# ScalarE's function tables loaded by hand, ahead of each stage's waits, in a two-layer recurrent decoder step on 8 cores

## What was changed

A new class keeps a list of the functions that each stage uses, in ScalarE's order, in the first of the two builds, and in the second picks the sets: at each place the set that holds the most functions ahead without a break. `table(...)` stands at the head of each stage, ahead of its waits, and writes a load only where the set held is another one.

```diff
+class Tables:
+    SETS = {"silu_and_others": ("silu", "tanh"), "natural_log_exp_and_others": ("exp", "ln"), "exp_and_others": ("exp", "tanh"),
+            "sqrt_and_others": ("sqrt",), "sigmoid_and_others": ("sigmoid", "tanh")}
+    def __init__(self, counts, engine):
+        self.counts, self.engine, self.held, self.n = counts, engine, None, 0
+        if not counts.final:
+            counts.functions = []
+        else:
+            self.plan = self.runs(counts.functions)
+    def runs(self, functions):
+        out = []
+        while len(out) < len(functions):
+            best = max(self.SETS, key=lambda s: self.run(s, functions[len(out):]))
+            out += [best] * self.run(best, functions[len(out):])
+        return out
+    def run(self, name, functions):
+        n = 0
+        while n < len(functions) and functions[n] in self.SETS[name]:
+            n += 1
+        return n
+    def load(self, n):
+        if self.counts.final and n < len(self.plan) and self.held != self.plan[n]:
+            self.engine.preload_act_table_set(self.plan[n])
+            self.held = self.plan[n]
+    def need(self, *functions):
+        self.load(self.n)
+        if not self.counts.final:
+            self.counts.functions += functions
+        self.n += len(functions)
...
             A = nc.scalar
+            tables = Tables(counts, A)
+            table = tables.need
...
             def root(ps, w, u):
                 samples = u == 1 and ps == (1 if w else 0)
+                table("ln", "exp")
...
                     elif st == "seg":
+                        table("exp")
                         act.wait_ge(*p_seg.at(ps, m))
...
                     elif st == "z":
+                        table("silu")
                         act.wait_ge(*p_z.at(ps, m))
...
                     elif st == "pg":
+                        table("sigmoid")
                         act.wait_ge(*p_pg.at(ps, layer, u, c))
...
                     elif st == "g":
+                        table("silu")
                         act.wait_ge(*p_g.at(ps, h))
...
                     elif st == "f":
+                        table("tanh")
                         act.wait_ge(*p_f.at(ps, h))
...
                     elif st == "fs":
+                        table("silu", "tanh")
                         act.wait_ge(*p_f.at("s", h))
...
                     elif st == "ln":
+                        table("ln")
                         act.wait_ge(*a_f.at(ps, h))
```

More of the change, by code:

```diff
@@ L1459, in branch_a @@
                     if st == "dt":
+                        table("exp", "ln")
                         act.wait_ge(*d_dt.at(ps, 0))
@@ L1553, in branch_a @@
                     elif st == "sq":
+                        table("sqrt")
                         act.wait_ge(*d_aa.at(ps, c))
```

## The computation

```python
D_MODEL, SEQ, D_B, H_C, EPS = 1024, 2048, 1024, 16, 1e-6
def rmsnorm(x, w):
    return x * lax.rsqrt(jnp.mean(x * x, axis=-1, keepdims=True) + EPS) * w
def per_layer_embed(h, p, w_proj, w_gate):
    return h + jax.nn.sigmoid(h @ w_gate) * (p @ w_proj)
# layer 0, branch a (RG-LRU): conv4, then
    r, gi = jax.nn.sigmoid(...), jax.nn.sigmoid(...)
    log_a = -LRU_C * r * jax.nn.softplus(-lam)
    a = jnp.exp(log_a)
    u = jnp.sqrt(-jnp.expm1(2.0 * log_a)) * (gi * x)     # h[t] = a[t] h[t-1] + u[t]
    a_out = h * jax.nn.silu(a_gate)
# layer 0, branch b (Mamba-2, chunks of 128): silu after conv4, dt = softplus(...)
    wts = cb * jnp.exp(seg) * dtc                        # y_diag, y_off, state
    y = (y + b_d * bx) * jax.nn.silu(b_z); yg = y * rsqrt(mean(y * y) + EPS)
    h = h + concat(a_out, b_out) @ w_out; h = per_layer_embed(h, ...)
# layer 1 (HGRN2), 16 heads of 128
    q, fx, v, gate = split(rmsnorm(h, w) @ w_in)
    g = jnp.logaddexp(jnp.log(lb), jnp.log1p(-lb) + jax.nn.log_sigmoid(fx))
    k = (1.0 - lb) * jax.nn.sigmoid(-fx)
    # chunks: exp of cumulative sums of g on q and k, a state per head
    o = o * rsqrt(mean(o * o) + EPS) * c_norm_w * jax.nn.silu(gate)
    h = h + o @ w_out; h = per_layer_embed(h, ...)
```

## The kernel as it stood

| | |
|---|---|
| time, median of 3 | 1785.01 us (1784.3 to 1785.54) |
| the profiled execution's own time | 1784.62 us |
| its span on the slowest core (core 1) | 1783.6 us |
| spans of the eight cores | 1765.8 to 1783.6 us |
| mean granted TensorE clock of a core | 0.947 to 0.957 |
| PE busy | 1552.0 us (87%) |
| VectorE busy | 1247.6 us (70%) |
| ScalarE busy | 1171.6 us (66%) |
| chain that ended last | PE 57%, DVE 15%, issue 10%, ACT 9%, DMA 6% |

### One profiled run, no edit

How to read it: one execution, slowest core, us unless ns; L and a number is a source line. 1 busy time by engine, 2 the same in 40 slices (tenths; PEclk the granted TensorE clock), 3 DMA queues, 4 the chain that set the end, 5 groups by cost and what they waited for, 6 DMA issues and landing times.

```text
span 1783.6 us, 32360 instructions; the slowest of 8 cores (1765.8 to 1783.6 us)
## 1 busy us (share of the span) xinstructions
PE 1552.0 (87%) x10970; PEld 859.8 (48%) x10970; DVE 1247.6 (70%) x1912; ACT 1171.6 (66%) x1808; POOL 308.2 (17%) x265
## 2 busy tenths in 40 slices
PE   5999798899899998779699988979888889988598
PEld 4444354444555555435344445544554555555345
DVE  4566568836888768836678868856677786777656
ACT  3788648826787657825488747755678774578433
POOL 1000000002342243300265700010111111111100
PEclk8999899989999999979899999989999999999699
DMA  9222720265584555635626371044866575856413
GB/s 191 36 37 41 125 45 5 34 87 74 75 116 62 92 77 100 119 120 107 138 73 125 89 130 25 1 80 53 129 123 127 119 141 120 110 124 151 114 28 111
DMA packets 230869, 162.97 MB, mean 91 GB/s; under 512 B 8547, under 2 KB 222863, under 8 KB 230646
## 3 DMA queue, kind: packets, MB, share of 16 engines
q0 software_dynamic: 114448, 80.26, 33.7%
q1 hardware_dynamic: 116262, 80.66, 16.7%
HBM read 205.65 MB, written 35.82 MB: 135 GB/s over the span
## 4 chain that ended last, share of the span: by engine, by line
PE 57%; DVE 15%; issue 10%; ACT 9%; DMA 6%; POOL 2%; SPq 1%; DVEq 0%; ACTq 0%; POOLq 0%
PE pb L788 18%; PE pb L1098 7%; PE pb L958 6%; PE pb L1141 6%; PE pb L1262 4%; PE pb L1045 2%; DMA wb<-ab_w_out 2%; PE pb L777 2%; DVE c_U L2336 2%; DVE c_B L2274 2%; DVE hs_lm L2296 1%; DVE c_At L2315 1%; ACT hs_S L1785 1%; DVE xnT L1891 1%; PE pb L902 1%
## 5 line engine op out<-in xcount | busy, mean ns | idle before, releaser
L788 PE MATMUL pb<-xnT,wb 128*128 128x512 bf16 x2432 | 559.3, 384 | 17.6 <-DVE xnT L1891 6.0
L788 PEld LDWEIGHTS pb<-xnT,wb 128*128 128x128 bf16 x2432 | 234.9, 98 | 299.4 <-issue 38.6
L1098 PE MATMUL pb<-mixT,wb 128*128 128x512 bf16 x512 | 123.0, 402 | 13.3 <-DVE mixT L2368 8.1
L958 PE MATMUL pb<-mixT,wb 128*128 128x512 bf16 x512 | 117.0, 385 | 11.1 <-DMA wb<-ab_w_out 9.9
L1262 PE MATMUL pb<-wb,xnT 128*128 128x256 bf16 x1024 | 124.1, 282 | 1.8 <-ACT rstd L1431 1.8
L1141 PE MATMUL pb<-xnT,wb 128*128 128x512 bf16 x512 | 120.9, 379 | 1.6 <-DVE hT L2049 1.6
L1262 PEld LDWEIGHTS pb<-wb,xnT 128*128 128x128 bf16 x1024 | 102.9, 101 | 20.8 <-issue 2.2
L2416 POOL DMA_DIRECT2D wb<-c_w_in x64 | 57.3, 900 | 274.8 <-PE pb L777 142.4
L2336 DVE SCALAR_TENSOR_TENSOR c_U<-c_U,c_sce,pb 128x128 f32<-128x128 f32 x224 | 77.7, 347 | 24.0 <-DVE c_U L2336 0.9
L2049 DVE TENSOR_TENSOR hT<-hT,pb 128x1024 f32<-128x1024 f32 x32 | 39.0, 1220 | 74.5 <-PE pb L1098 74.5
L1098 PEld LDWEIGHTS pb<-mixT,wb 128*128 128x128 bf16 x512 | 51.7, 102 | 80.3 <-issue 28.9
(11 more groups left out here) (350 smaller groups left out, 3484.0 us busy)
## 6 DMA issues: line engine op xcount, KB each, us to landing
wb<-c_w_in POOLq DMA_DIRECT2D x64, 512.0 KB, 9.7
wb<-ab_w_in POOLq DMA_DIRECT2D x18, 1024.0 KB, 13.7
hs_S<-sc SPq DMA_DIRECT2D x32, 512.0 KB, 5.9
cs<-hs_S SPq DMA_DIRECT2D x32, 512.0 KB, 4.0
xin<-xp SPq DMA_DIRECT2D x4, 2048.0 KB, 13.5
wb<-ab_w_out POOLq DMA_DIRECT2D x8, 1024.0 KB, 12.5
wb<-ple_gate POOLq DMA_DIRECT2D x8, 1024.0 KB, 8.9
wb<-c_w_out POOLq DMA_DIRECT2D x8, 1024.0 KB, 11.6
```

The lines of the kernel that those rows point to most:

```text
L788: i = T.matmul(pb[:, 512 * u:512 * u + 512], lhsT=wt[:, kc, fcol:fcol + 128], rhs=xnT[:, kc, 512 * u:512 * u + 512], start=kc == 0, stop=k ...
L958: i = T.matmul(pb[:, t0:t0 + 512], lhsT=w[:, k, (c % 4) * 128:(c % 4) * 128 + 128], rhs=mixT[:, slots[k], t0:t0 + 512], start=k == 0, stop ...
L1098: i = T.matmul(pb[:, 512 * c:512 * c + 512], lhsT=w[:, k, f0:f0 + 128], rhs=mixT[:, slot(k), 512 * u:512 * u + 512], start=k == 0, stop=k ...
```

## Forecast, written ahead of the run

The prediction took PE to bound most of the kernel (busy 87% of the span). Its terms summed to 16.5 us, cut to 13 for waits coming back, giving 1772 us with a range of 1761 to 1781.

## Measured

Change in run time: -0.3%.

The kernel after takes 1780.03 us against 1785.13 us (medians of 8 runs each): ratio 0.997, 95% interval 0.9957 to 0.9983, so 5 us are gained, and the interval allows 3.0 to 7.7 us. Some runs show a lower granted clock on one die and a longer time (three of the 8 after, one of the 8 before), and all ratios, intervals and mean clocks of whole runs in this document leave such runs out. The forecast was 1772 us with a range up to 1781. The time moved the way that was forecast, by less than half of the 13 us.

A forecast was written before the change was run, and what follows sets the result against it.

The forecast's parts named there:

- Only loads that stand on a chain through ScalarE count: Whole kernel: PE busy 87%, ScalarE 66%; only loads on ScalarE's chain count, and loads move into idle time ahead.
- Layer c, pass 1: Silu load after PE's matmul: PE waits 14 times, 12.1 us; hiding 10.6 us of idle time should return about 7.
- Layer c, pass 0: Tanh and silu share one set; about 16 loads (20.5 us of ScalarE) go, ln comes earlier: 2 to 3 us.
- Branch b: 11.4 us of idle time lies before silu loads, but PE has other work: 2 us for both passes.
- Branch a 1 us, the seams 3, the start 1: Branch a (PE 97 to 98% busy) 1 us; seams' serial norm ln and first sigmoid 3; load at the start 1.
- Part comes back, so 13 of 16.5 us: Whole kernel: part of the 16.5 us sum comes back as waits for VectorE or weights, leaving 13.
- The other side, 1790 us through a lower granted clock: Whole kernel: earlier ScalarE shifts PE's gaps, the slowest core's clock falls, ending at 1790 us; chance of slower 0.03.

## Review

### Why the prediction was right in direction and more than twice too large

The main cause of the gain is the place of some 35 table loads in branch b. There PE's product for the next chunk's state needs the PSUM bank that ScalarE's copy to `mixT` empties, the copy comes behind the gate's silu, and a load of 1.283 us stood ahead of that silu, behind the wait for PE's gate projection; ahead of the wait it runs in ScalarE's idle time. With these loads alone ahead of their waits the kernel took 0.9965 (0.9951 to 0.998) of the time before, about 6 us less; with all others ahead and these behind, 0.999 (0.9977 to 1.0002), about 2 us less. That branch b's loads make most of the gain is shown by these two kernels; that it comes by way of this copy is read from the traces, where PE's wait for it is 9.9 to 10.3 us with branch b's loads behind and 6.1 with them ahead (kernels before, after, all behind, branch b's behind, branch b's alone ahead; mean of 8 cores). The gain fell short because the loads of layer c, where most was expected, gave next to none: with these alone behind, the kernel took 0.9958 (0.9944 to 0.9972) of the time before, no more than with all ahead (0.997, 0.9957 to 0.9983).

- **Only loads that stand on a chain through ScalarE count, and moving them hides the idle time ahead of them.** Right. With all loads written by hand but behind the waits the kernel took 1.0013 (0.9998 to 1.0027) of the time before. The hand-written form gains nothing by itself; the place makes the gain.
- **Layer c, pass 1: PE waits 12.1 us for the silu, hiding 10.6 us of idle time returns 7.** This step failed, and it is the largest. The wait did fall, to 4.5 us, but PE's next projection did not start earlier. PE was waiting to do the second 8 of a head's 16 outer products for the samples, which need the PSUM banks that the silu empties. The projection behind them needs another pair of banks, which a VectorE add of 1.22 us empties, and that add ended 0.09 us before the silu's path did. From the first outer product to the projection it was 2.09 us before and after (median over cores and heads). With the silu's load alone put back behind its wait the waits were 12.2 us again and the kernel no slower (0.995, 0.9928 to 0.9972). When the add was cut to 4 of its 8 samples (the update of the other 4 left out), the move did count: the same 2.09 us were 1.97 with the loads behind and 1.70 with them ahead. A wait in the list says what ended last for one instruction; the instruction behind it may have had a second one of the same length.
- **Layer c, pass 0: tanh and silu follow each other and share a set, so 16 loads go, worth 2 to 3 us.** Wrong twice. A small exp, of `c_sce`, stands between them in ScalarE's order, as its stage numbers (0.7997 tanh, 0.9595 exp, 1.08 silu) and the timeline both show, and the loads stayed 192. The Trainium skill, ScalarE activation tables: per-element evaluation and per-set limits, section Table sets in the compiler and the runtime, says that the compiler places loads by "greedy longest run", the rule that the change writes out; that both kernels have 192 loads agrees with it. And when the exp was moved so that 15 loads did go (177 left), the time was 0.9964 (0.9951 to 0.9978), against 0.997 (0.9957 to 0.9983) without: of 19.2 us of ScalarE's work removed, no gain shows clear of the noise. Nor was there idle time to move loads into: the trace before has 5.2 us ahead of the 47 loads of this pass, 4.1 of them ahead of the first.
- **Branch b: 11.4 us of idle time before the silu loads, but PE has other work: 2 us for both passes.** The mechanism is there, the size is mis-set by a factor of two to three. The gate's silu is followed on ScalarE by the copy to `mixT`, which empties the one bank that PE's next state product takes, and PE waited 10.1 us for that copy before and 6.5 after. The two complementary kernels put branch b at some 4 to 6 us, and by the traces its two passes are 3.7 us shorter with its loads ahead (261.8 against 265.5 us, means over six and four kernels).
- **Branch a 1 us, the seams 3, the start 1.** Together these 5 us are about 2 us: with branch b's loads behind and the rest, layer c's included, ahead, the kernel was 0.1% (-0.02 to 0.23) faster. In the traces the first seam was 1.0 us shorter in the kernel after (104.3 to 103.3), the others, branch a and the start within 0.4 us.
- **Part comes back, so 13 of 16.5 us.** The allowance was too small. What failed to come was not a share of everything but nearly all of layer c, 9 to 10 us of the sum.
- **The other side, 1790 us through a lower granted clock.** Not reached, though the clock did fall a little, to 0.9487 in the kernel after, where the kernel before had 0.9512 to 0.9521 at other times (means over runs and cores). A part of what the moved loads gave in layer c may have gone there; no run separates the two.

What is left open: the kernel after gained 5 us and two kernels that differ from it by loads worth little or nothing 7 to 9 us (0.9958 with all of layer c's loads behind, 0.995 with the silu's of pass 1 behind). Their three intervals share 0.9957 to 0.9972, so the gain is 5 to 8 us and no finer. Nor is it settled whether layer c's loads give nothing: the traces leave room for some 2 us.

### What to carry to other kernels

A list of waits prices a load only after the instruction behind the waiting one has been followed too: find its other inputs and the buffers that it needs, and when they came free. If they came free at the same time, the wait costs nothing. For loads moved ahead of waits look at short serial chains that go back and forth between engines, not at the stage with the most loads; and before counting loads as saved, list the functions in the engine's own order.

### What the runs showed of the hardware

A switch of the table set cost 1.28 us and nothing beside it. In a head of layer c, pass 0, of the kernel after, the activation ahead of the load ends at 622.89 us, the load starts at 622.91 and ends at 624.19, and the next activation starts at 624.20. The Trainium skill, ScalarE: Activation LUTs, section What ACT_TABLE_LOAD costs, gives 1283 ns for the load, which the rows here have to the nanosecond, and a drain of about 1380 ns beside it, for which this timeline has no room: by the 2.66 us in all that it gives a switch, the time to be hidden would be estimated about twice as large. The measurement decides.

The granted clock was lower where the silu's load of layer c, pass 1, stands ahead of its wait. Between the first and last head of layer c, pass 1, PE was at the 1.2 GHz level for this long (sum of the trace's clock records, mean of 8 cores, which differ by 2 to 5 us), and at 2.4 GHz otherwise:

| kernel | us at 1.2 GHz |
|---|---|
| silu's load behind: before, all loads behind, the silu's alone behind, layer c's loads behind, branch b's alone ahead | 11.1, 12.4, 9.8, 7.3, 9.4 |
| silu's load ahead: after, the small exp moved, branch b's loads behind | 18.8, 14.5, 18.8 |
| VectorE's add cut to 4 of 8 samples: loads behind, loads ahead | 3.4, 11.1 |

The mean granted clock of a whole run, over runs and cores, was 0.9487, 0.9491 and 0.9497 in the second row's kernels and 0.9507 to 0.9521 in those of the first, the kernel before measured beside the others included. PE's gaps around the outer products changed (in one head 0.82 us ahead of the second set became 0.21, and 0.67 us ahead of the projection is new); that this is what lowers the clock was not tested. PE's busy time in that stretch was 339.9 us in the kernel after and 338.2 before, with some 5 us between cores of one run, so that an estimate of what the clock took back there is 1 to 2 us and not clear of the noise.
